# Own tokens' query and short convolution as whole fp32 products, and an earlier low part for each early x slice

## The chip, the cores and the metric

The kernel runs on the 8 cores of one Trainium2 chip, one program with other data on each. The metric is the device time in microseconds of the slowest core for one execution. Two times are compared as medians of runs.

## The reference, cut to what matters

One layer of a decoder, batch 1, 1024 tokens, width 1024, all in float32:

```python
h = RMSNorm(x) * (1 + scale) + shift              # scale, shift, gate = W_ada silu(c) + b_ada
cb, cc, cx, cz, q, k, v, az, qi, ki, wi = split(h @ w_in)    # 9 groups of 512 columns, then 64 and 8
conv = cb * causal_conv3(cc * cx)
score = sum over 8 heads of wi * relu(qi @ layernorm(ki)^T)   # the best 256 keys of each query are kept
attn = softmax(q k^T / 8 - slope * distance, kept keys only) @ v
y = group_rmsnorm([conv, attn]) * gain * silu([cz, az])
out = RMSNorm(x + gate * (y @ w_out)) * final_gain
```

## The kernel before, in words

Each core owns 128 query tokens and computes keys and values for all 1024 tokens itself. x comes turned (the width on the partitions) in 8 slices, and rolled so that the own tokens are the last 128. The engines run five instruction streams written out by hand, which meet in semaphores; no planner orders anything. What sets the order of the work is the order of the text in each engine's block.

**Two kinds of product.** Most products are made of parts: a float32 operand a is held as a high part (rounded to fp32r by ScalarE's copy) and a low part (a minus high, by GpSimd or VectorE), and a product takes three TensorE instructions in fp32r, high by high, high by low, low by high. Where both operands are plain F32 tiles, TensorE takes whole fp32 in one instruction, which the trace shows as two records. The output product (`project_out`, L1415), the turning of the index key by `centre` (L1256) and the transposes (L1223, L1229) are such.

**The ring.** Weights come as slabs of 128x1024 through `ring_raw`, `ring_hi` and `ring_lo`, 5 slots each, in the order of STREAM: k0 k1 qi0-3 k3, az cz cb q (4 each), g0-7 (gate), cc0 cx0 ... cc3 cx3, wo0-2. SyncE's `load` (L373 to L383) waits, for the slab i, until the slab i-5 is used: `w_used`, counted by TensorE, or `gate_added` for the gate's. `slab_high` (L585, ScalarE, recorded as L587) makes the high part after the transfer, `slab_low` (L471, GpSimd, recorded as L474) the low part after that, and TensorE waits for `w_low`. The other five wo slabs go to free places (L434) once the selection is made.

**The own tokens.** `h_own` holds h of the 128 own tokens and 2 tokens ahead of them (130 columns) as low part (index 0) and high part (index 1). `project` (L1212 to L1214) uses it for qi, az, cz, cb and q: 24 fp32r products of 512 columns for each group. `conv_slab(t, a)` (L1362) uses it for a 128-column block of cc (a=0) or cx (a=1): for each of 8 slices of the width one product of 260 columns (high weight, both parts of h, L1373) and one of 130 (low weight, L1374). ScalarE's `conv_copy` (L761) takes both results out of PSUM, GpSimd's `conv_product` adds the two parts (L530), multiplies cc by cx (L533) and clears the halo (L537), `conv_taps` (L548, L552) adds two of the three taps, ScalarE's `conv_started` the third (L793).

**Order of the stages on TensorE.** Index key, k0 and k1 for each x slice as it comes, with the sum of squares of x (L1196) behind slice 5; k2, qi, wi; 8 score products and k3; az, values of blocks 0 and 1, cz, block 2, cb, block 3, q, blocks 4 to 6, the bias row of the values (L1337, L1338, spread by L1343), block 7, turning of q (L1229); then `conv_slab(0,0)`, `(0,1)`, `(1,0)`, logits of head 0 (L1358, L1359), `(1,1)`, logits of head 1; then the loop over heads: `turn_p(h)` (L1223), logits of h+2, for h below 2 both conv slabs of block h+2, and `weigh(h-1)` (L1405). Logits go to one bank, so those of a head wait for the mask of the head before.

**VectorE.** From the last score on it runs a binary search for the 256th score, 32 steps (L992, L995, L996) with other work between them at fixed steps (values' low parts L969, `queries_scaled` L982 behind step 26), and then the tail: ties counted by two scans (L1018 to L1020), L1022, L1024, the low part of the turned query (L900), and L1026, which ends the selection (`selected`). Then come the masks (L1051) and the low parts of the turned weights (L1057).

**GpSimd** has, behind the q slabs, the clearing of `gate_part` (L515), the distances (L517), eight gate additions (L525), the low parts of cc0, cx0, cc1 and cx1, and then conv. ScalarE has slab parts between the values' copies: those of cc0, cx0, cc1, cx1 and cc2 stand ahead of and around the copies of the bias row (L742, L748) and of block 7.

**x slices on VectorE** (L863 to L883): `modulate(0, kt)` (L848) makes a scale row from a slab of w_ada, `scaled_low(kt)` (L860) the low part of a slice, `sum_square(kt)` (L856) adds its squares. The first of them stand in the order scale row 0, scale row 1, low part 0, then for kt = 1 to 4: scale row kt+1, low part kt, squares kt.

## Time and profile before

| | us |
|---|---|
| median of 3 runs (lowest, highest) | 260.8 (259.52, 261.75) |
| the profiled execution | 262.44 |
| its span on core 7, the slowest | 260.6 |
| spans of the eight cores | 254.2 to 260.6 |
| busy on core 7: TensorE, VectorE, GpSimd, ScalarE | 225.1, 192.6, 134.1, 132.5 |

Rows of the trace give times in us from the span's start. PE is TensorE, DVE is VectorE, ACT ScalarE, POOL GpSimd, SPq SyncE's queue. In brackets at the end of a row stands how long the engine had been idle before it and what released it. The granted clock is given as a share of 2.4 GHz, so 0.50 is 1.2 GHz. A TensorE record's duration overlaps the next one's, so the pace is read from the starts.

### The profile page before, as it was taken

To read this page: it belongs to the slowest core of one execution; us is meant where nothing else is said; L and a number is where in the kernel's file an instruction comes from. 1 tells how busy PE (TensorE), PEld (TensorE's weight loads), DVE (VectorE), ACT (ScalarE), POOL (GpSimd) and SP (SyncE) were. 2 spreads that over 40 slices of the span, in tenths; PEclk is the share of its full clock that TensorE was granted. 3 is DMA by queue.
4 is the path that set the end of the run, shared out by engine and by line. 5 is a ranking of instruction groups with operands and counts; after the bars stand their busy time and mean duration, and the time that the engine had idled before them with its cause. 6 is when DMAs were issued, how large, how long until landed. Compare 5 with 4: busy or idle time off the path is not lost.

```text
span 260.6 us, 3131 instructions; the slowest of 8 cores (254.2 to 260.6 us)
## 1 busy us (share of the span) xinstructions
PE 225.1 (86%) x1107; PEld 181.2 (70%) x1107; DVE 192.6 (74%) x335; ACT 132.5 (51%) x184; POOL 134.1 (51%) x133
## 2 busy tenths in 40 slices
PE   4138998996998899999999999986899499999990
PEld 4026886885896578888878788565888497987430
DVE  1169999679555899999999999999834307999125
ACT  5374455175847894194346344545238115577102
POOL 7582000028625559949597749999864817200000
PEclk9858999799999999999999999999579779999996
DMA  6999999979940000751746645773279500400002
GB/s 104 274 338 309 294 313 335 332 255 227 336 162 0 0 3 0 215 190 63 233 121 228 147 179 168 224 196 140 80 188 320 217 3 0 165 1 0 0 0 80
DMA packets 12595, 41.94 MB, mean 161 GB/s; under 512 B 1442, under 2 KB 1442, under 8 KB 12580
## 3 DMA queue, kind: packets, MB, share of 16 engines
q1 hardware_dynamic: 12580, 41.75, 51.6%
q8 instruction: 8, 0.13, 0.2%
q14 instruction: 7, 0.06, 0.1%
HBM read 41.22 MB, written 0.52 MB: 160 GB/s over the span
## 4 chain that ended last, share of the span: by engine, by line
PE 52%; DMA 14%; POOL 10%; DVE 8%; SPq 6%; ACT 5%; issue 3%; DVEq 0%; POOLq 0%
DMA x_in<-xt 8%; POOL late_b L525 8%; PE ps_p L1373 6%; PE ps_p L1415 5%; PE ps_m L1405 5%; PE ps_m L1292 4%; DMA ring_raw<-stream 4%; SPq L389 3%; PE ps_p L1212 2%; PE ps_l L1223 2%; SPq L373 2%; DMA late_b<-gate_bias 2%; PE ps_p L1213 2%; PE ps_p L1214 2%; PE ps_l L1292 2%
## 5 line engine op out<-in xcount | busy, mean ns | idle before, releaser
L474 POOL TENSOR_TENSOR ring_lo<-ring_raw,ring_hi 128x1024 fp32r<-128x1024 f32 x31 | 78.0, 2530 | 66.5 <-ACT ring_hi L587 66.5
L587 ACT ACTIVATE ring_hi<-ring_raw 128x1024 fp32r<-128x1024 f32 x31 | 32.4, 1056 | 20.3 <-DMA ring_raw<-stream 20.3
L992 DVE TENSOR_SCALAR_CACHE_REDUCE over<-score,cand 128x1024 bf16<-128x1024 f32 x25 | 31.9, 1277 | 0.6
L1292 PE MATMUL ps_l<-wv_hi,h_both 128*128 128x512 f32 x96 | 30.2, 389 | 0.0
L1373 PE MATMUL ps_p<-h_own,ring_hi 128*128 128x260 f32 x64 | 22.0, 432 | 6.8 <-POOL ring_lo L474 4.2
L1057 DVE TENSOR_TENSOR pt<-ps_l,pt 128x512 fp32r<-128x512 f32 x16 | 10.3, 684 | 16.6 <-ACT pt L774 16.6
L525 POOL TENSOR_TENSOR late_b<-late_b,ring_raw 128x1024 f32<-128x1024 f32 x8 | 19.5, 2439 | 5.7 <-DMA late_b<-gate_bias 4.7
L1373 PEld LDWEIGHTS ps_p<-h_own,ring_hi 128*128 128x128 f32 x64 | 16.8, 262 | 7.9 <-issue 4.8
L1292 PEld LDWEIGHTS ps_l<-wv_hi,h_both 128*128 128x128 f32 x96 | 18.0, 188 | 3.9
L1292 PE MATMUL ps_l<-wv_lo,h_both 128*128 128x512 f32 x48 | 18.7, 390 | 0.0
L848 DVE CUSTOM_DVE_ANT_0 ada<-ada,ps_m,vec 128x1024 f32<-128x1024 f32 x8 | 10.2, 1279 | 10.9 <-DMA ada<-w_ada 10.9
L1374 PE MATMUL ps_p<-h_own,ring_lo 128*128 128x130 f32 x64 | 17.2, 269 | 0.0
L1374 PEld LDWEIGHTS ps_p<-h_own,ring_lo 128*128 128x128 f32 x64 | 17.0, 266 | 0.1
L1161 PE MATMUL ps_l<-h_both,wki_cat 128*128 128x512 f32 x16 | 7.6, 474 | 10.9 <-DVE h_both L860 10.9
L1405 PEld LDWEIGHTS ps_m<-v_s,pt 128*128 128x128 f32 x128 | 15.2, 192 | 0.5 <-DVE pt L1057 0.2
L1405 PE MATMUL ps_m<-v_s,pt 128*128 128x128 f32 x128 | 15.5, 274 | 0.0
L583 ACT ACTIVATE h_both<-x_in,mod 128x1024 fp32r<-128x1024 f32 x8 | 9.1, 1148 | 12.3 <-DMA x_in<-xt 10.4
L1148 PE MATMUL ps_l<-h_both,ring_hi 128*128 128x512 f32 x32 | 13.3, 415 | 0.2 <-DVE score L961 0.2
L1051 DVE CUSTOM_DVE_ANT_0 logit<-ps_l,score 128x1024 f32<-128x1024 f32 x8 | 9.7, 1216 | 4.9 <-PE ps_l L1359 4.9
L752 ACT ACTIVATE logit<-logit,neg_max 128x1024 f32<-128x1024 f32 x8 | 9.2, 1150 | 7.7 <-DVE neg_max L1051 7.7
L1149 PE MATMUL ps_l<-h_both,ring_hi 128*128 128x512 f32 x32 | 13.0, 405 | 0.0
L774 ACT ACTIVATE pt<-ps_l 128x512 fp32r<-128x512 f32 x16 | 8.7, 592 | 8.4 <-PE ps_l L1223 8.4
(242 smaller groups left out, 588.7 us busy)
## 6 DMA issues: line engine op xcount, KB each, us to landing
ring_raw<-stream SPq DMA_DIRECT2D x42, 512.0 KB, 6.1
ada<-w_ada SPq DMA_DIRECT2D x16, 512.0 KB, 19.1
x_in<-xt SPq DMA_DIRECT2D x8, 512.0 KB, 18.5
wv_raw<-w_v SPq DMA_DIRECT2D x4, 512.0 KB, 9.9
late_b<-stream SPq DMA_DIRECT2D x3, 512.0 KB, 8.6
late_a<-stream SPq DMA_DIRECT2D x2, 512.0 KB, 9.9
k_raw<-w_k SPq DMA_DIRECT2D x1, 512.0 KB, 21.0
late_b<-xo SPq DMA_DIRECT2D x1, 512.0 KB, 3.8
```

The costliest lines, as they stand in the source:

```text
L474: G.tensor_tensor(part(ring_lo, name), part(ring_raw, name), part(ring_hi, name).bitcast(F32), ALU.subtract).then_inc(w_low, 1)
L525: G.tensor_tensor(gate_part, gate_part, part(ring_raw, f"g{k}", k=2, n=HALF), ALU.add).then_inc(gate_added, 1)
L587: A.activation(part(ring_hi, name), part(ring_raw, name), ACT.Copy).then_inc(w_high, 1)
L992: link(V.tensor_scalar(junk[:], score[:], cand[:, 0:1].bitcast(F32), 0.0, ALU.is_ge, ALU.add, accum_out=cnt[:, 0:1]))
L1057: V.tensor_tensor(pt[:, h % 2, 1, cols(half)], ps_l[:, 1, cols(half)], pt[:, h % 2, 0, cols(half)].bitcast(F32), ALU.subtract).then_inc(pt ...
L1148: T.matmul(dst, hi, h_hi[:, kt, cols(half)], start=(kt == 0), stop=False)
L1149: ins = T.matmul(dst, hi, h_lo[:, kt, cols(half)], start=False, stop=False)
L1292: ins = T.matmul(dst, h[:, kt, tok], w[:, kt, :], start=(i == 0), stop=(i == 3 * KT - 1))
L1373: T.matmul(dst, hi[:, kt, :], h_own[:, kt].rearrange("p a n -> p (a n)"), start=(kt == 0), stop=False)
L1374: last = T.matmul(dst[:, 0:CW], lo[:, kt, :], h_own[:, kt, 1, :], start=False, stop=(kt == KT - 1))
L1405: last = T.matmul(dst, pt[:, h % 2, half, kt * P:(kt + 1) * P], v_s[:, kt, h, :], start=(kt == 0 and half == 0), stop=(kt == NT - 1 and ha ...
L1415: last = T.matmul(ps_p[:, half, :], yt[:, kt, :], slab[:, half, :], start=(kt == 0), stop=(kt == KT - 1))
```

## The change

The groups q, cc and cx are no longer split into parts. The own tokens' two parts are added back into one F32 tile (`own_raw`, GpSimd), and q and conv are whole fp32 products of that tile and the raw slab, 8 instructions for q and 8 of 130 columns for each conv slab. ScalarE's and GpSimd's parts of these 12 slabs go, and with them the addition in `conv_product`; `conv_copy` takes 130 columns of each bank. GpSimd's conv order becomes product t, taps t for each t. SyncE's rule for a free slot now reads `w_used` for these slabs as before, with the counting tables adapted. On VectorE the low part of slice 0 stands ahead of scale row 1, and for kt = 1 to 3 the low part of slice kt ahead of scale row kt+1.

```diff
@@ -54,11 +54,12 @@
           + [f"{n}{i}" for n in ("az", "cz", "cb", "q") for i in range(4)] + [f"g{i}" for i in range(KT)]
           + [n for t in range(CT) for n in (f"cc{t}", f"cx{t}")] + [f"wo{i}" for i in range(3)])
 APART = [f"wo{i}" for i in range(3, KT)]
+RAW = ("q", "cc", "cx")
 PLACE = {n: i for i, n in enumerate(STREAM + APART)}
 
-SPLIT = {n: i for i, n in enumerate(n for n in STREAM if n[0] not in "gw")}
-
-USED = {n: i for i, n in enumerate(["k0", "k1"] + [f"qi{i}" for i in range(4)] + ["k2"] + list(SPLIT)[6:])}
+SPLIT = {n: i for i, n in enumerate(n for n in STREAM if n[0] not in "gw" and n[:-1] not in RAW)}
+
+USED = {n: i for i, n in enumerate(["k0", "k1"] + [f"qi{i}" for i in range(4)] + ["k2"] + [n for n in STREAM[PLACE["k3"]:] if n[0] not in "gw"])}
 
 TAKEN = {1: 0, 0: 1, 2: 2, 3: 3}
 
@@ -164,10 +165,11 @@
         rank, neg_dist, equal = rows2(late_a, 4), rows2(late_a, 6), rows2(late_b, 6)
         score2 = score[:].rearrange("p (h n) -> p h n", h=2)
         q_raw = rows2(late_a, 0)
+        own_raw = h_raw[:, :, 0, :]
         conv_t, u, y_a = row(late_a, 1), row(late_a, 2, CT * CW), row(late_a, 3)
         y_sq, y_c, o_raw, tap_out = row(late_a, 0), row(late_a, 4), row(late_a, 5), late_a[:, 3, HALF:HALF + P]
         b_v2, b_v = row(late_a, 3), late_a[:, 5, HALF:S]
-        conv_in = late_b[:, 0:2, 0:4 * CW].rearrange("p t (a c n) -> p t a c n", a=2, c=2)
+        conv_in = late_b[:, 0:2, 0:2 * CW].rearrange("p t (a n) -> p t a n", a=2)
         final_gain, x_own, gate_part, gate_all = (rows2(late_b, r) for r in (0, 2, 4, 6))
         result, scaled, fin_sq = rows2(late_a, 0), rows2(late_a, 2), rows2(late_a, 4)
 
@@ -376,7 +378,7 @@
                 i = PLACE[name]
                 if i >= SLOTS:
                     before = STREAM[i - SLOTS]
-                    if before in SPLIT:
+                    if before[0] != "g":
                         sp.wait_ge(w_used, USED[before] + 1)
                     else:
                         sp.wait_ge(gate_added, int(before[1:]) + 1)
@@ -506,9 +508,11 @@
                 two = slice(2 * i, 2 * i + 2)
                 G.tensor_tensor(wv_lo[:, two, :], wv_raw[:, two, :], wv_hi[:, two, :].bitcast(F32),
                                 ALU.subtract).then_inc(wv_low, 1)
-            for group in ("cz", "cb", "q"):
+            for group in ("cz", "cb"):
                 for i in range(4):
                     slab_low(f"{group}{i}")
+            pool.wait_ge(w_used, USED["cb3"] + 1)
+            G.tensor_tensor(own_raw, h_own[:, :, 1, :].bitcast(F32), h_own[:, :, 0, :].bitcast(F32), ALU.add).then_inc(own_joined, 1)
 
             pool.wait_ge(w_used, USED["k3"] + 1)
             pool.wait_ge(v_mm, NT // 2)
@@ -527,10 +531,7 @@
             def conv_product(t):
 
                 pool.wait_ge(conv_copied, t + 1)
-                G.tensor_tensor(conv_in[:, t % 2, :, 0, :], conv_in[:, t % 2, :, 0, :], conv_in[:, t % 2, :, 1, :],
-                                ALU.add).then_inc(conv_added, 1)
-                pool.wait_ge(conv_added, t + 1)
-                G.tensor_tensor(u[:, t * CW:(t + 1) * CW], conv_in[:, t % 2, 0, 0, :], conv_in[:, t % 2, 1, 0, :],
+                G.tensor_tensor(u[:, t * CW:(t + 1) * CW], conv_in[:, t % 2, 0, :], conv_in[:, t % 2, 1, :],
                                 ALU.mult).then_inc(u_made, 1)
                 pool.wait_ge(u_made, t + 1)
                 before = u[:, t * CW:t * CW + HALO]
@@ -551,20 +552,10 @@
                     dst = conv_t[:, t * P:(t + 1) * P]
                     G.tensor_tensor(dst, dst, tap_out, ALU.add).then_inc(conv_tap, 1)
 
-            for name in ("cc0", "cx0", "cc1", "cx1"):
-                slab_low(name)
-            pool.wait_ge(selected, 1)
-            conv_product(0)
-            slab_low("cc2")
-            conv_product(1)
-            slab_low("cx2")
-            conv_taps(0)
-            slab_low("cc3")
-            slab_low("cx3")
-            conv_taps(1)
-            for t in range(2, CT):
+            for t in range(CT):
                 conv_product(t)
                 conv_taps(t)
+
         @block.scalar
         def _(act):
             A = nc.scalar
@@ -719,12 +710,8 @@
             slab_high("cb2")
             slab_high("cb3")
             value_high(2)
-            slab_high("q0")
             act.wait_ge(w_used, USED["cb3"] + 1)
             A.activation(c_b[:], ps_m[:, 0, :], ACT.Copy).then_inc(cb_copied, 1)
-            slab_high("q1")
-            slab_high("q2")
-            slab_high("q3")
             value_high(3)
             for k in range(4):
                 gate_slab(k)
@@ -735,13 +722,8 @@
             value_high(6)
             for k in range(6, KT):
                 gate_slab(k)
-            slab_high("cc0")
-            slab_high("cx0")
-            slab_high("cc1")
             act.wait_ge(bv_summed, 1)
             A.activation(b_v2[0:2, :], ps_p[0:2, 0, :], ACT.Copy).then_inc(bv_taken, 1)
-            slab_high("cx1")
-            slab_high("cc2")
             value_high(7)
             turned_high(q2, ps_m, q_turned, q_high)
             act.wait_ge(bv_spread, 1)
@@ -757,11 +739,9 @@
                 act.wait_ge(w_used, USED[f"cx{t}"] + 1)
                 if t >= 2:
                     act.wait_ge(u_made, t - 1)
-                src = ps_p[:, :, 0:2 * CW]
-                A.activation(conv_in[:, t % 2].rearrange("p a c n -> p a (c n)"), src, ACT.Copy).then_inc(conv_copied, 1)
+                A.activation(conv_in[:, t % 2], ps_p[:, :, 0:CW], ACT.Copy).then_inc(conv_copied, 1)
 
             conv_copy(0)
-            slab_high("cx2")
             softmax_exp(0)
             conv_copy(1)
             softmax_exp(1)
@@ -798,9 +778,6 @@
                 turned_p_high(h)
                 if 1 <= h < HEADS - 1:
                     softmax_exp(h + 1)
-                if h == 0:
-                    slab_high("cc3")
-                    slab_high("cx3")
                 if h < 2:
                     conv_copy(h + 2)
                 if h < CT:
@@ -865,14 +842,17 @@
             V.tensor_scalar(centre_gain[:], centre_gain[:], vec[:, V_KG:V_KG + 1], None, ALU.mult).then_inc(centre_scaled, 1)
             dve.wait_ge(silu_saved, 1)
             modulate(0, 0, silu_bank)
-            modulate(0, 1, silu_bank)
             scaled_low(0)
             dve.wait_ge(centre_turned, 1)
             V.tensor_scalar(centre[:, 1, :], ps_p[:, 1, 0:HD], 1.0, None, ALU.mult).then_inc(centre_done, 1)
-            for kt in range(1, 5):
+            modulate(0, 1, silu_bank)
+            for kt in range(1, 4):
+                scaled_low(kt)
                 modulate(0, kt + 1, silu_bank)
-                scaled_low(kt)
                 sum_square(kt)
+            modulate(0, 5, silu_bank)
+            scaled_low(4)
+            sum_square(4)
             modulate(0, 6, silu_bank)
             scaled_low(5)
             sum_square(5)
@@ -1327,7 +1307,14 @@
             project("cb", ps_m[:, 0, :])
             value_passes(3)
             pe.wait_ge(v_low, 2)
-            project("q", ps_m[:, 1, :])
+            pe.wait_ge(own_joined, 1)
+            for i in range(4):
+                pe.wait_ge(*loaded(f"q{i}"))
+                for j in range(2):
+                    kt = 2 * i + j
+                    last = T.matmul(ps_m[:, 1, :], own_raw[:, kt, HALO:CW], part(ring_raw, f"q{i}", k=2, n=HALF)[:, j, :],
+                                    start=(kt == 0), stop=(kt == KT - 1))
+                last.then_inc(w_used, 1)
             for t in range(4, 7):
                 value_passes(t)
 
@@ -1366,12 +1353,10 @@
                     pe.wait_ge(*((bv_taken, 1), (bv_copied, 1))[a])
                 else:
                     pe.wait_ge(conv_copied, t)
-                pe.wait_ge(w_low, SPLIT[name] + 1)
-                hi, lo = (part(r, name, k=KT, n=P) for r in (ring_hi, ring_lo))
-                dst = ps_p[:, a, 0:2 * CW]
+                pe.wait_ge(*loaded(name))
+                slab = part(ring_raw, name, k=KT, n=P)
                 for kt in range(KT):
-                    T.matmul(dst, hi[:, kt, :], h_own[:, kt].rearrange("p a n -> p (a n)"), start=(kt == 0), stop=False)
-                    last = T.matmul(dst[:, 0:CW], lo[:, kt, :], h_own[:, kt, 1, :], start=False, stop=(kt == KT - 1))
+                    last = T.matmul(ps_p[:, a, 0:CW], slab[:, kt, :], own_raw[:, kt, :], start=(kt == 0), stop=(kt == KT - 1))
                 last.then_inc(w_used, 1)
 
             conv_slab(0, 0)
```

## Rows read from the trace of the kernel before

**Rows 1.** head of the page: span, instructions, spans of the eight cores
```profile
span 260.6 us, 3131 instructions; the slowest of 8 cores (254.2 to 260.6 us)
```

**Rows 2.** VectorE timeline at the selection: start us, us, engine, line, operation, operands [idle before]
```profile
174.74 3.19 DVE L1020 TENSOR_TENSOR_SCAN late_a<-late_b,late_a 128x512 f32<-128x512 f32 x1
...
178.63 2.55 DVE L1022 SCALAR_TENSOR_TENSOR late_b<-late_a,cnt,late_b 128x1024 f32<-128x1024 f32 x1
...
181.88 2.62 DVE L1024 SCALAR_TENSOR_TENSOR late_a<-score,level,late_b 128x1024 f32<-128x1024 f32 x1
184.53 1.29 DVE L900 TENSOR_TENSOR q<-ps_m,q 128x512 fp32r<-128x512 f32 x2
185.74 2.08 DVE L1026 SCALAR_TENSOR_TENSOR score<-late_a 128x1024 f32<-128x1024 f32 x1
190.57 1.22 DVE L1051 CUSTOM_DVE_ANT_0 logit<-ps_l,score 128x1024 f32<-128x1024 f32 x1 [2.75 <-PE ps_l L1359]
```

**Rows 3.** GpSimd timeline: start us, us, engine, line, operation
```profile
173.58 13.15 POOL L474 TENSOR_TENSOR ring_lo<-ring_raw,ring_hi 128x1024 fp32r<-128x1024 f32 x4
```

**Rows 4.** VectorE and GpSimd timelines in the first 26 us
```profile
19.76 2.68 DVE L860 SCALAR_TENSOR_TENSOR h_both<-x_in,mod,h_both 128x1024 fp32r<-128x1024 f32 x1
...
25.13 1.28 DVE L860 SCALAR_TENSOR_TENSOR h_both<-x_in,mod,h_both 128x1024 fp32r<-128x1024 f32 x1
...
18.97 2.38 POOL L474 TENSOR_TENSOR ring_lo<-ring_raw,ring_hi 128x1024 fp32r<-128x1024 f32 x1
```

**Rows 5.** TensorE timeline: conv products, the waits ahead of them, first weighing
```profile
174.46 1.09 PE L1343 MATMUL ps_p<-late_a,ones 2*128 2x512 f32 x2 [0.73 <-ACT late_a L742]
...
176.99 0.36 PE L1373 MATMUL ps_p<-h_own,ring_hi 128*128 128x260 f32 x1 [0.42 <-POOL ring_lo L474]
...
178.64 0.34 PE L1373 MATMUL ps_p<-h_own,ring_hi 128*128 128x260 f32 x1
...
180.99 0.39 PE L1373 MATMUL ps_p<-h_own,ring_hi 128*128 128x260 f32 x1 [1.95 <-ACT late_a L748]
...
192.75 0.44 PE L1358 MATMUL ps_l<-k_s,q 128*128 128x512 f32 x1
...
205.61 0.56 PE L1373 MATMUL ps_p<-h_own,ring_hi 128*128 128x260 f32 x1 [3.75 <-POOL ring_lo L474]
...
212.09 0.43 PE L1373 MATMUL ps_p<-h_own,ring_hi 128*128 128x260 f32 x1
...
212.42 0.83 PE L1405 MATMUL ps_m<-v_s,pt 128*128 128x128 f32 x6
```

**Rows 6.** ScalarE timeline: a slab part in conv's stage
```profile
177.84 1.06 ACT L587 ACTIVATE ring_hi<-ring_raw 128x1024 fp32r<-128x1024 f32 x1 [1.23 <-DMA ring_raw<-stream]
```

**Rows 7.** windows: length, PE, PEld, DVE, ACT, POOL busy (instructions), clock, DMA share, GB/s
```profile
184.00:190.00 6.00, 5.31 (x22) 4.82 (x22) 3.79 (x4) 1.55 (x2) 4.66 (x5) 0.50 0.28 87
...
206.00:212.00 6.00, 6.00 (x30) 6.00 (x30) 0.00 (x0) 0.00 (x0) 1.78 (x1) 0.50 0.01 3
212.00:230.00 18.00, 18.00 (x135) 16.28 (x134) 13.12 (x32) 10.60 (x20) 7.68 (x18) 0.99 0.17 60
```

**Rows 8.** chain in order of time: two stretches of whole fp32 products
```profile
70.22 1.78 PE ps_l L1256 x16
...
240.07 3.44 PE ps_p L1415 x8
```

**Rows 9.** TensorE timeline: end of cb, first product of q, first after q
```profile
136.86 0.39 PE L1292 MATMUL ps_l<-wv_hi,h_both 128*128 128x512 f32 x1
...
142.30 0.39 PE L1212 MATMUL ps_m<-ring_hi,h_own 128*128 128x512 f32 x1
...
148.09 0.39 PE L1292 MATMUL ps_l<-wv_hi,h_both 128*128 128x512 f32 x1
```

**Rows 10.** TensorE timeline: the sum of squares of x
```profile
43.34 2.06 PE L1196 MATMUL ps_m<-ones,sq 128*128 128x1 f32 x16 [1.08 <-DVE sq L856]
```

**Rows 11.** TensorE timeline of core 6: its first weighing
```profile
205.99 1.95 PE L1405 MATMUL ps_m<-v_s,pt 128*128 128x128 f32 x16
```

More of the change, by code:

```diff
@@ L250, in build @@
         conv_copied = sem("conv_copied")
-        conv_added = sem("conv_added")
         u_made = sem("u_made")
@@ L289, in build @@
         own_low = sem("own_low")
+        own_joined = sem("own_joined")
         k_raw_made = sem("k_raw_made")
```

## Prediction, made before the changed kernel ran

> **What bounds the kernel now.** I read the spans of the cores first, then the waits and timelines of the engines from 100 us on, then the granted clock in windows, and last the first 50 us. Core 7 is the slowest, 260.6 us; the fastest core takes 254.2 us [rows 1]. The profiled execution took 262.44 us, so 1.84 us lie around the span; the median of the runs shown is 260.8 us.
>
> Until 185.74 + 2.08 = 187.8 us [rows 2] VectorE sets the pace. Its binary search for the 256th score runs without a gap worth naming, and then comes a tail of whole-row operations. In that tail the operations with two inputs in SBUF are slow: L1022 takes 2.55 us, L1024 2.62 us, L1026 2.08 us [rows 2]. During all of them GpSimd makes low parts of conv slabs (four in 13.15 us from 173.58 us) [rows 3]. The first 26 us show what such an operation costs with and without a neighbour: L860, also two SBUF inputs and 1024 elements, takes 2.68 us at 19.76 us, beside a GpSimd slab part that runs from 18.97 us, and 1.28 us at 25.13 us, when GpSimd is idle [rows 4].
>
> From 187.8 us to the first weighing (L1405) at 212.42 us TensorE's queue sets the pace, and much of it is waiting or slow clock. The first mask (L1051) starts only at 190.57 us, after 2.75 us of waiting for logits [rows 2]. The logits were queued behind three conv slabs. The second of these had waited 1.95 us for a copy on ScalarE (L748) [rows 5], which stood behind a slab part that itself waited for a transfer [rows 6]. TensorE waited again, 3.75 us, for the low part of cc3, and then ran the 16 product pairs of cc3 and cx3 at clock 0.50, that is 1.2 GHz [rows 5, 7]. After 212 us TensorE is busy in all of the 18 us to 230 us [rows 7]; there is nothing for this change there.
>
> **The change, part by part.**
>
> *Conv products.* A slab was 8 pairs of fp32r products (260 and 130 columns). At the full clock 7 steps take 178.64 - 176.99 = 1.65 us, 0.236 us a pair and 1.9 us a slab. At the half clock 15 steps take 212.09 - 205.61 = 6.48 us, 0.432 us a pair [rows 5]. Now it is 8 whole fp32 products of 130 columns. The trace has no such product. The nearest row is L1256, whole fp32 on 128 columns: 8 products (16 records) in 1.78 us, 0.22 us each [rows 8]. Two more columns in 128 are under 2%. The bounds are 0.20 and 0.25 us. I take 0.225 us, 1.8 us a slab. So TensorE's own work hardly changes; the gain is in what it no longer waits for.
>
> *Query.* 24 fp32r products, with their small waits, took 148.09 - 142.30 = 5.79 us [rows 9]. Now they are 8 whole fp32 products of 512 columns. L1415 is that shape: 8 records are 4 products in 3.44 us, 0.86 us each [rows 8]. So q takes 6.9 us, 1.1 us more. VectorE takes q only behind step 26 of its search, in the order written by hand, and did not wait for it, so the 1.1 us fall on TensorE's arrival at conv, not on VectorE.
>
> *Slab parts.* 12 ScalarE copies (about 1.06 us, rows 6) and 12 GpSimd subtractions (2.4 to 3.3 us, rows 3 and 4) go. The four of q lay beside value products; those of conv are the waits above.
>
> *The join.* One GpSimd addition of 1040 elements is new. Subtractions of 1024 elements take 2.38 us [rows 4] and 13.15/4 = 3.3 us [rows 3]; strided operands could take it to 5 us, twice the first. I take 2.5. It waits for the last cb product, issued at 136.86 us, so it ends about 139.6 us, and q starts at 142.30 us [rows 9]. It is hidden by the value products of block 3, and even 5 us would be. Behind it on GpSimd are the clearing and the eight gate additions. These no longer queue behind four q subtractions, but the transfer of the gate's bias stays behind the ring transfer of g3, which waits for the third q slab: 1 us later or earlier. I keep their end at 173.6 us, where the first conv subtraction began [rows 3]. It is off the path then.
>
> *VectorE's tail.* After 173.6 us GpSimd has only the two short operations of the first conv product until conv's taps. L1022 falls from 2.55 to 1.28, L1024 from 2.62 to 1.28, L1026 from 2.08 to 1.28 us: 3.4 us, with L860 as the price. The bounds are 0 (the slowness is the operations' own) and 5 us (the second scan, L1020, shortens too). The scan's 3.19 us was also measured beside GpSimd [rows 2]; no row shows it alone. I take no gain for it, because 6.2 ns an element is far more than the 2.5 ns that the neighbour leaves to other operations.
> The Trainium skill, "DVE: opcode table, instruction layouts, handler registers and perf-mode slots", Feedback, says that the scan runs at half throughput. By that rule, an estimate, 512 elements alone would be near 1.3 us, and the sum below would have 1.9 us more for VectorE.
>
> *TensorE up to the first logits.* Conv started at 176.99 us after 0.42 us for a low part and, one step before, 0.73 us for the bias row's copy behind slab parts [rows 5]. Both waits go and q's 1.1 us come: 176.9 us. Slab cc0 ends at 178.7. The bias copy, no longer behind the slab part at 177.84 us, is done before that, so cx0 ends at 180.5. The copy of conv's banks on ScalarE follows (0.6 us, an estimate from 1.06 us for 1024 elements, rows 6), then cc1 to 182.9. The low part of the query left VectorE at 184.53 + 1.29 = 185.8 us [rows 2]; less 2.6 us of the tail, 183.2 us. Four logits products at the step of q's (5.79/24 = 0.24 us, rows 9) end at 184.1. The selection ends at 187.8 - 3.4 = 184.4 us, and the first mask starts there: 6.2 us earlier than 190.57. Of this 2.75 us are the wait and 3.4 us the tail.
>
> *From the first mask to the first weighing*, 21.85 us before. What goes: (a) the second logits waited until 192.75 us for cx1 at the half clock [rows 5], though the first mask was over at 190.57 + 1.22 = 191.8; cx1 now runs under that mask, 0.95 us. (b) The wait of 3.75 us for cc3's low part. (c) Cc3 and cx3 took 212.42 - 205.61 = 6.8 us and take 3.7: 3.1 us. Sum 7.8 us. The raw slabs must have landed: cx2 is issued when cc0 is used (178.7), cc3 when cx0 is (180.5), cx3 when cc1 is (182.9); they are wanted at 189, 195 and 196 us. All the five transfers of w_out still wait for the selection, behind them.
>
> *The x slices.* Slice 0's low part no longer waits for the second scale row, so TensorE starts about 3.8 us earlier. But the sum of squares needs the last slice of x, which arrives at the same time. VectorE has the same operations in the last three slices, and TensorE only waits longer than the present 1.08 us ahead of the squares' products (2.06 us) [rows 10]. I take 0. Bounds: 1.4 us gained if the following half-clock stretch goes, 2 us lost if the products of the squares run at the half clock.
>
> **Sum.** 6.2 + 7.8 = 14.0 us. 262.4 - 14.0 = 248.4 us against its own execution. Against the median of the runs the same sum gives 246.8. Terms (a) and (c) are partly what makes core 7 long, so I say 248.0 us. The other cores don't cap it: core 6, whose first weighing starts at 205.99 us [rows 11], comes to about 197.5 by the same chain (its VectorE is a microsecond ahead at most), and its span to 254.2 - 8.5 = 245.7.
>
> **Rivals.**
> 1. The scan shortens as well. VectorE then ends the selection at 182.5, but TensorE's slab cc1 ends at 182.9, so logits end at 183.8 and only 0.6 us come on top: 247.4 us. For it: the scan too has two SBUF inputs. Against it: its time per element.
> 2. The half clock stays for one episode. Before, the clock stood at 0.50 after the wait of 1.95 us (184 to 190 us) and again after that of 3.75 us [rows 5, 7]. Now the largest gap is about 0.6 us. An episode of some 6.5 us as before puts 3.2 us back: 251.6 us.
> 3. VectorE's tail stays slow, since something else than GpSimd slows it. The selection ends at 187.8, 3.4 us late: 251.8 us. Against it: L860's two durations.
> 4. Slower than before. TensorE stays at 1.2 GHz from conv on. Some 20 us of its work between 177 and 198 us and the following 18 us that are fully busy [rows 7] double in part: it decides once more than 14 us of full-clock work run at half speed. With 20 us so it is 268 us. Against it: both stretches of whole fp32 products ran at the full rate (0.22 and 0.86 us) [rows 8].
> 5. The change does not release the path: a raw slab lands late, or GpSimd's taps, now ahead of the second conv product, hold up the copies. A wait of 3 us: 251 us. Taps and product take about 2.6 us and are ready some 3 us before cx3's copy.
>
> **How the numbers follow.** Forecast 0.48; rival 1 0.15; 2 0.14; 3 0.10; 4 0.02; 5 0.09; 0.02 for a case in which several small losses eat the gain. Range: rivals 1, 2, 3 and 5 and the x bounds give 246 to 254; with the difference between the profiled execution and the median below, 244.5 to 253.5 us. About 1% (2.6 us) is what can be told from no change. All cases but the fourth and the last clear it: faster 0.96, same 0.02, slower 0.02.
>
> **What would show it.** Right: L1022 and L1024 near 1.28 us; first mask near 184.4 us; first weighing near 198.3 us; q in 6.9 us; no wait for GpSimd ahead of conv; clock 1.00 from 177 to 212 us; the squares' products near 43.3 us. Wrong: a conv product over 0.25 us at the full clock, a clock of 0.50 between 177 and 198 us, squares later than 44 us, or a new wait on a transfer ahead of cc3.

## The result, and the profile after

The changed kernel takes 248.36 us (median of 4 runs, 247.86 to 249.81); the kernel before, beside it, 261.27 us (259.52 to 262.35). The ratio is 0.9528, with an interval from 0.9477 to 0.958. It was timed twice more, on other chips: 0.9568 (0.9515 to 0.962) and 0.9549 (0.9488 to 0.961). Some executions fall into a slower state of the chip; the medians are over all executions, the ratios over the fast ones alone. The profiled execution took 248.79 us, against 262.44 before. That is 13.65 us less, where the sum of the prediction was 14.0; between the medians it is 12.9 us.

The head of the page after, and shares of the chain that ended last:

```profile
span 246.8 us, 3087 instructions; the slowest of 8 cores (243.5 to 246.8 us)
...
PE 67%; DVE 12%; DMA 9%; SPq 6%; ACT 3%; issue 2%; DVEq 0%
```

Core 2 is the slowest now. The cores lie 3.3 us apart, where they lay 6.4 us apart [rows 1]. GpSimd, which had 10% of the chain before (most of it gate additions, then the low part ahead of cc3), has no share in it. The rows below are those of core 2; line numbers have moved (L1359 is the conv product, L1315 the query, L1390 the weighing, L1031 the mask, L1345 and L1346 the logits, L1176 the squares).

VectorE's tail after, from the timeline (start, duration, engine, line, operation; in brackets the idle time before it and its releaser). It answers to [rows 2]:

```profile
171.16 3.30 DVE L999 TENSOR_TENSOR_SCAN late_a<-late_b 128x512 f32<-128x512 f32 x1
174.49 1.28 DVE L1000 TENSOR_TENSOR_SCAN late_a<-late_b,late_a 128x512 f32<-128x512 f32 x1
...
176.48 1.28 DVE L1002 SCALAR_TENSOR_TENSOR late_b<-late_a,cnt,late_b 128x1024 f32<-128x1024 f32 x1
...
178.46 1.28 DVE L1004 SCALAR_TENSOR_TENSOR late_a<-score,level,late_b 128x1024 f32<-128x1024 f32 x1
179.77 1.29 DVE L880 TENSOR_TENSOR q<-ps_m,q 128x512 fp32r<-128x512 f32 x2
180.97 1.22 DVE L1006 SCALAR_TENSOR_TENSOR score<-late_a 128x1024 f32<-128x1024 f32 x1
184.72 1.23 DVE L1031 CUSTOM_DVE_ANT_0 logit<-ps_l,score 128x1024 f32<-128x1024 f32 x1 [2.53 <-PE ps_l L1346]
```

GpSimd beside it, in its own timeline ([rows 3] before):

```profile
137.70 2.04 POOL L515 TENSOR_TENSOR h_raw<-h_own 128x1040 f32<-128x1040 f32 x1 [1.92 <-PE ps_m L1194]
...
168.16 5.21 POOL L529 TENSOR_TENSOR late_b<-late_b,ring_raw 128x1024 f32<-128x1024 f32 x2 [0.22 <-ACT ring_raw L696]
...
181.62 0.85 POOL L534 TENSOR_TENSOR late_a<-late_b 128x130 f32<-128x130 f32 x1 [8.25 <-ACT late_b L742]
```

Read the two together. GpSimd's gate additions end at 168.16 + 5.21 = 173.4 us. The first scan began beside them and took 3.30 us. The second began 1.1 us after they had ended and took 1.28 us; before it took 3.19 us [rows 2]. L1002, L1004 and L1006 fell in the same way, from 2.55, 2.62 and 2.08 us to 1.28, 1.28 and 1.22. The selection ends at 182.19 us, 5.6 us earlier than before. Then VectorE waits 2.53 us for logits, and the first mask starts at 184.72 us. On this path VectorE had waited before too, 2.75 us [rows 2]; but then three of the eight cores had no wait ahead of the first mask, and now all eight wait, 1.88 to 2.55 us. So TensorE sets the start of the first mask on every core.

TensorE after, from the timeline, answering to [rows 5, 9, 10]:

```profile
42.78 2.90 PE L1176 MATMUL ps_m<-ones,sq 128*128 128x1 f32 x16 [3.60 <-DVE sq L833]
...
142.94 7.03 PE L1315 MATMUL ps_m<-ring_raw,h_raw 128*128 128x512 f32 x16
149.41 0.79 PE L1272 MATMUL ps_l<-wv_hi,h_both 128*128 128x512 f32 x1
...
177.38 3.74 PE L1359 MATMUL ps_p<-h_raw,ring_raw 128*128 128x130 f32 x32
181.59 2.05 PE L1359 MATMUL ps_p<-h_raw,ring_raw 128*128 128x130 f32 x16 [0.48 <-ACT late_b L742]
183.40 0.48 PE L1345 MATMUL ps_l<-k_s,q 128*128 128x512 f32 x1
...
184.19 0.39 PE L1346 MATMUL ps_l<-k_s,q 128*128 128x512 f32 x1
...
195.00 3.73 PE L1359 MATMUL ps_p<-h_raw,ring_raw 128*128 128x130 f32 x32
198.49 1.98 PE L1390 MATMUL ps_m<-v_s,pt 128*128 128x128 f32 x16
```

The chain that ended last gives the same slabs without the overlap of their last record:

```profile
177.54 3.59 PE ps_p L1359 x32
```

Two slabs, 32 records, take 3.59 us, so 1.8 us a slab. Cc3 and cx3 at 195.00 us run at the same pace, behind no wait (the fourth and last pair of conv slabs); before they took 6.8 us behind a wait of 3.75 us [rows 5]. The query's records start at 142.94 and the next work at 149.41 us: 6.47 us, against 5.79 [rows 9].

The windows (length; busy time and count of PE, PEld, DVE, ACT and POOL; granted clock; DMA share; GB/s), where those of before had a clock of 0.50 in two places [rows 7]:

```profile
177.00:184.00 7.00, 6.52 (x56) 6.24 (x55) 5.12 (x6) 1.96 (x4) 1.11 (x2) 1.00 0.41 126
184.00:200.00 16.00, 15.77 (x125) 14.60 (x123) 7.32 (x12) 7.36 (x15) 2.61 (x7) 1.00 0.91 282
200.00:212.00 12.00, 12.00 (x87) 10.47 (x85) 9.17 (x20) 7.36 (x14) 5.98 (x16) 1.00 0.34 122
```

TensorE has the full clock throughout and is busy in 34.3 of these 35 us. On every core the way from the first mask to the first weighing is now 13.77 to 13.80 us; before it was 20.86 to 22.41.

### The profile page after: what moved, and what is told of

Read it like the earlier page. It is cut to its first block, busy times and chain, and to the rows that moved or that the text cites. A ratio compares the mean times of both kernels' runs of the same rounds, so it can differ in the third digit from the quotient of the medians.

```text
span 246.8 us, 3087 instructions; the slowest of 8 cores (243.5 to 246.8 us)
## 1 busy us (share of the span) xinstructions
PE 220.7 (89%) x1099; PEld 174.2 (71%) x1099; DVE 185.6 (75%) x335; ACT 120.0 (49%) x172; POOL 100.9 (41%) x118
## 4 chain that ended last, share of the span: by engine, by line
PE 67%; DVE 12%; DMA 9%; SPq 6%; ACT 3%; issue 2%; DVEq 0%
PE ps_l L1272 13%; DMA x_in<-xt 9%; PE ps_p L1359 6%; PE ps_p L1400 6%; PE ps_m L1272 4%; SPq L391 3%; PE ps_m L1390 3%; PE ps_m L1315 3%; PE ps_p L1192 2%; SPq L375 2%; PE ps_p L1194 2%; PE ps_p L1193 2%; PE ps_l L1128 2%; PE ps_l L1129 2%; PE ps_l L1131 2%
## 5 line engine op out<-in xcount | busy, mean ns | idle before, releaser
L476 POOL TENSOR_TENSOR ring_lo<-ring_raw,ring_hi 128x1024 fp32r<-128x1024 f32 x19 | 45.9, 2425 | 66.3 <-ACT ring_hi L578 66.3
L1272 PE MATMUL ps_l<-wv_hi,h_both 128*128 128x512 f32 x96 | 30.7, 394 | 0.0
L578 ACT ACTIVATE ring_hi<-ring_raw 128x1024 fp32r<-128x1024 f32 x19 | 19.8, 1055 | 10.0 <-DMA ring_raw<-stream 10.0
L1359 PE MATMUL ps_p<-h_raw,ring_raw 128*128 128x130 f32 x128 | 15.2, 276 | 0.5 <-ACT late_b L742 0.5
L1390 PEld LDWEIGHTS ps_m<-v_s,pt 128*128 128x128 f32 x128 | 15.2, 192 | 0.5 <-DVE pt L1037 0.2
L1359 PEld LDWEIGHTS ps_p<-h_raw,ring_raw 128*128 128x128 f32 x128 | 14.9, 191 | 0.9 <-ACT late_b L742 0.7
L1390 PE MATMUL ps_m<-v_s,pt 128*128 128x128 f32 x128 | 15.5, 274 | 0.0
L825 DVE CUSTOM_DVE_ANT_0 ada<-ada,ps_m,vec 128x1024 f32<-128x1024 f32 x8 | 10.2, 1276 | 6.0 <-ACT silu_row L586 4.8
L1128 PE MATMUL ps_l<-h_both,ring_hi 128*128 128x512 f32 x32 | 13.7, 429 | 0.7 <-POOL ring_lo L476 0.5
L837 DVE SCALAR_TENSOR_TENSOR h_both<-x_in,mod,h_both 128x1024 fp32r<-128x1024 f32 x8 | 10.3, 1282 | 4.8 <-ACT h_both L574 4.7
L1131 PE MATMUL ps_l<-h_both,ring_lo 128*128 128x512 f32 x32 | 13.4, 420 | 0.0
L1129 PE MATMUL ps_l<-h_both,ring_hi 128*128 128x512 f32 x32 | 13.4, 419 | 0.0
L1141 PE MATMUL ps_l<-h_both,wki_cat 128*128 128x512 f32 x16 | 8.1, 504 | 5.4 <-DVE h_both L837 5.4
L1031 DVE CUSTOM_DVE_ANT_0 logit<-ps_l,score 128x1024 f32<-128x1024 f32 x8 | 9.7, 1218 | 3.9 <-PE ps_l L1346 3.9
L687 ACT ACTIVATE v_s<-ps_l,root 128x512 fp32r<-128x512 f32 x6 | 4.1, 688 | 17.2 <-PE ps_l L1272 17.2
## 6 DMA issues: line engine op xcount, KB each, us to landing
k_raw<-w_k SPq DMA_DIRECT2D x1, 512.0 KB, 21.4
```

What stands on the lines that cost most here:

```text
L476: G.tensor_tensor(part(ring_lo, name), part(ring_raw, name), part(ring_hi, name).bitcast(F32), ALU.subtract).then_inc(w_low, 1)
L578: A.activation(part(ring_hi, name), part(ring_raw, name), ACT.Copy).then_inc(w_high, 1)
L837: V.scalar_tensor_tensor(h_lo[:, kt, :], x_in[:, kt, :], mod[:, 0, kt:kt + 1], h_hi[:, kt, :].bitcast(F32), ALU.mult, ALU.subtract).then_i ...
L1128: T.matmul(dst, hi, h_hi[:, kt, cols(half)], start=(kt == 0), stop=False)
L1129: ins = T.matmul(dst, hi, h_lo[:, kt, cols(half)], start=False, stop=False)
L1131: ins = T.matmul(dst, lo, h_hi[:, kt, cols(half)], start=False, stop=(kt == KT - 1))
```

## The experiments

The theory was that the time came from three things that go with the slab parts: TensorE's waits for parts, GpSimd as VectorE's neighbour in the tail, and the slow clock behind the waits; that the form of the products gives nothing by itself; and that the x order is worth nothing. The first four ran together on one chip, the next four on another, the last three on a third. Each has its ratio to the kernel before on its chip. The changed kernel itself came first, as a base for the others.

**The changed kernel again** (`a_again`). No edit.

> The changed kernel itself, once more, as the measure for the others of this group. All theories: 247.9 to 249.8 us, ratio to before about 0.953.

249.71 us, ratio 0.9568 (0.9515 to 0.962).

**The x order alone, taken back** (`e1_old_x`).

```diff
             modulate(0, 0, silu_bank)
+            modulate(0, 1, silu_bank)
             scaled_low(0)
...
-            modulate(0, 1, silu_bank)
-            for kt in range(1, 4):
-                scaled_low(kt)
+            for kt in range(1, 5):
                 modulate(0, kt + 1, silu_bank)
+                scaled_low(kt)
```

> The changed kernel with the old order of scale rows and low parts of x on VectorE. Theory (the sum of squares waits for the last x slice, so the x edit is worth nothing): within 0.5 us of the changed kernel. Rival A: the squares' products started up to 2 us earlier on six cores of the changed kernel, so the x edit is worth 1 to 2 us and this kernel is that much slower. Rival B: the longer idle time ahead of the squares costs clock, so this kernel is up to 1 us faster.

249.43 us, ratio 0.957 (0.9523 to 0.9617): the same as with the x edit.

**The x order alone, in the kernel before** (`e2_x_only`). The other half of the pair: all of the change but the x order is undone (RAW empty, the slab parts and old products back).

> The kernel before with only the x edit. Theory: within 0.5 us of before. Rival A: 1 to 2 us faster than before. Rival B: up to 1 us slower.

262.2 us, ratio 1.0016 (0.9975 to 1.0057). Both ways round the x edit is worth nothing that can be measured; the intervals leave about 1 us either way open. Yet something moves in the trace. On the mean of the eight cores the squares' products start at 41.57 us with it and at 42.32 us without (changed kernel and `e1_old_x`), and at 41.51 and 42.19 us in two kernels below that differ in the same way (`e3_q_split`, `e12_q_split_old_x`). This lead is not seen behind them in the changed kernel. Core 0 of either kernel shows how the waits stand, in its timeline; first the changed kernel:

```profile
41.66 1.99 PE L1176 MATMUL ps_m<-ones,sq 128*128 128x1 f32 x16 [1.79 <-DVE sq L833]
...
50.46 1.24 DVE L899 TENSOR_TENSOR h_raw<-x_in,r_all 128x1040 f32<-128x1040 f32 x1 [2.29 <-ACT r_all L608]
```

and `e1_old_x`:

```profile
42.05 1.95 PE L1173 MATMUL ps_m<-ones,sq 128*128 128x1 f32 x16
...
49.29 1.24 DVE L896 TENSOR_TENSOR h_raw<-x_in,r_all 128x1040 f32<-128x1040 f32 x1 [1.19 <-ACT r_all L608]
```

TensorE, having done slice 0 earlier, waits longer for the squares: 1.79 us on this core, where the other kernel shows no wait, and 3.60 us on core 2. There the 16 one-column products then took 2.90 us, at a granted clock of 0.63 from 42.8 to 45.7 us. VectorE's first operation behind them is not earlier with the edit: 50.79 us on the mean of the cores, against 49.73. But the repeats of the changed kernel spread from 50.6 to 51.9 us in this, another kernel with the old order has 50.22, and in the pair of this run the edit has the earlier start, 50.77 us against 51.20 (squares' products at 41.34, against 42.98). So behind the squares even the sign stays open.

**The query split again** (`e3_q_split`). Only cc and cx are whole; q has its parts and 24 products, and the join follows it.

```diff
-RAW = ("q", "cc", "cx")
+RAW = ("cc", "cx")
...
-            for group in ("cz", "cb"):
+            for group in ("cz", "cb", "q"):
...
-            pe.wait_ge(own_joined, 1)
-            for i in range(4):
...
+            project("q", ps_m[:, 1, :])
```

> The changed kernel with the query in fp32r parts again (24 products, ScalarE's and GpSimd's parts back), conv whole, the two parts of the own tokens joined after q. Theory (TensorE's queue bounds the stage since the change, and the fp32 query costs it 6.47 us against 5.8): 0.7 to 1.1 us faster than the changed kernel. Rival (the four parts on GpSimd delay the gate additions, which run into VectorE's tail): no faster, or up to 1 us slower.

247.36 us, ratio 0.951 (0.9445 to 0.9574). The first weighing is at 194.89 us on the mean of the cores, against 196.20 (196.27 in the repeat on this chip): 1.3 us earlier.

**Whole conv products, but the old waits** (`e6_old_waits`). Cc and cx get their high and low parts on ScalarE and GpSimd again, which no product reads; TensorE waits for the low part as before, and multiplies the whole slab. The low part is written over the high part, so the rows name `ring_hi`. GpSimd's work beside VectorE's tail and ScalarE's queue are back with the waits.

```diff
-RAW = ("q", "cc", "cx")
+RAW = ("q",)
...
+            for name in ("cc0", "cx0", "cc1", "cx1"):
+                slab_low(name)
...
-                pe.wait_ge(*loaded(name))
+                pe.wait_ge(w_low, SPLIT[name] + 1)
```

> The changed kernel with conv's products whole as they are, but with ScalarE's and GpSimd's parts of the eight conv slabs made as before, in the old order of both engines, and TensorE waiting for each low part (which goes to the high part's place, so that the raw slab is still there to read). Theory (the gain is the waits, GpSimd's neighbourhood and the clock behind the waits, not the form of the product): within 3 us of the kernel before, 257 to 261 us. Rival (the whole fp32 product is what makes it fast): 248 to 250 us.

258.8 us, ratio 0.9876 (0.9822 to 0.9931). Against the changed kernel's 0.9568 this gives back 3.1% of 262.05, 8.1 us of about 11.3. (The changed kernel did not run on this second chip; 0.9568 is from the first. The last kernel of this chip, below, equals it in time and has 0.9563.) The timeline of its slowest core, 1, shows how:

```profile
181.05 2.02 PE L1379 MATMUL ps_p<-h_raw,ring_raw 128*128 128x130 f32 x16 [1.20 <-POOL ring_hi L476]
184.33 2.02 PE L1379 MATMUL ps_p<-h_raw,ring_raw 128*128 128x130 f32 x16 [1.26 <-POOL ring_hi L476]
...
202.53 6.45 PE L1379 MATMUL ps_p<-h_raw,ring_raw 128*128 128x130 f32 x32 [3.53 <-POOL ring_hi L476]
```

and its window around the last of them:

```profile
202.00:209.00 7.00, 6.47 (x35) 6.50 (x35) 0.00 (x0) 0.00 (x0) 2.68 (x2) 0.57 0.35 143
```

The same 32 records that take 3.73 us in the changed kernel take 6.45 here, after a wait of 3.53 us for a part, at a clock of 0.57. So the form of the product isn't what gains; what went with the parts is. On the mean of the cores the first mask is at 186.5 us and the first weighing at 205.8; the changed kernel has 182.4 and 196.2, the kernel before 187.1 and 208.5. Counted from the first scan, so that it doesn't matter how late an execution was there, the mask comes 3.1 us later than in the changed kernel and the weighing 8.6 us. Of the 5.6 us between the two (19.4 for 13.8), 4.2 are there on cores 0 and 2 as well, which take 18.0 us with a clock of 1.00 from 184 to 209 us. The other six, each with a slower stretch in that time, take 18.9 to 20.3. So on the mean the parts and their waits cost 4.2 us there and the clock behind them 1.4.

This kernel is 3.2 us faster than the one before. In the traces the first weighing is 2.7 us earlier, of which 2.0 lie between mask and weighing, 19.4 us against 21.4. From 184 to 192 us its clock is 1.00 on seven of the eight cores and 0.94 on the other; before it was between 0.51 and 0.83 on five of them. So at least one of the slow stretches is gone with the q parts and the shorter queues. What took it away was not taken apart.

**GpSimd busy in the tail, no wait for it** (`e4_busy_pool`). Four subtractions of 128x1024 on a part of the ring that nobody reads, behind the gate additions. The work is added; nothing waits for its result.

```diff
+            for i in range(4):
+                G.tensor_tensor(ring_hi[:, i, :], ring_hi[:, i, :].bitcast(F32), ring_hi[:, 4, :].bitcast(F32), ALU.subtract)
```

> The changed kernel with four subtractions of 1024 elements on GpSimd, on tiles that nobody needs, where the four conv parts were (behind the last gate addition). Theory: VectorE's tail gets its old durations back (second scan 3.2, L1002 2.55, L1004 2.6 us), the selection ends near 187.6 instead of 182.2 us, the first mask is 2.9 us later than the 184.7 of the changed kernel, and so is the end: 251 to 253 us. Rival A (the tail's slowness is not GpSimd's): durations stay 1.28 us and time stays near 249. Rival B (the longer wait of TensorE also costs clock): 254 to 256 us.

254.42 us, ratio 0.9721 (0.9657 to 0.9786), 1.5% or some 4 us over the changed kernel. The durations are those of the theory, but the time lies in the range of rival B (254 to 256 us), over the theory's 251 to 253. The timelines of its core 1, first GpSimd's:

```profile
172.06 13.11 POOL L532 TENSOR_TENSOR ring_hi<-ring_hi 128x1024 fp32r<-128x1024 f32 x4
```

and VectorE's:

```profile
173.21 3.20 DVE L1003 TENSOR_TENSOR_SCAN late_a<-late_b,late_a 128x512 f32<-128x512 f32 x1
...
177.11 2.54 DVE L1005 SCALAR_TENSOR_TENSOR late_b<-late_a,cnt,late_b 128x1024 f32<-128x1024 f32 x1
...
180.35 2.59 DVE L1007 SCALAR_TENSOR_TENSOR late_a<-score,level,late_b 128x1024 f32<-128x1024 f32 x1
...
186.29 1.23 DVE L1034 CUSTOM_DVE_ANT_0 logit<-ps_l,score 128x1024 f32<-128x1024 f32 x1
```

and TensorE's:

```profile
184.32 0.50 PE L1348 MATMUL ps_l<-k_s,q 128*128 128x512 f32 x1 [2.56 <-DVE q L883]
...
185.54 3.40 PE L1362 MATMUL ps_p<-h_raw,ring_raw 128*128 128x130 f32 x16
```

Here is the neighbour by itself. The second scan is back at 3.2 us, the next two at 2.5 and 2.6 us, as before. The mask has no wait ahead of it: VectorE sets its start again. From the second scan to the mask it is 13.1 us here and 10.2 us in the changed kernel, 2.9 us. The rest goes with the clock: TensorE now waits 2.56 us for VectorE's low part of the query, and from 184 to 192 us the granted clock lies between 0.59 and 0.96 on five of the eight cores (0, 1, 3, 5 and 7), where the changed kernel had 1.00 on all. These five take 14.7 to 15.7 us from mask to weighing, the other three 13.7, as the changed kernel does. On core 1 slab cc1, at 185.54 us, takes 3.40 us for 1.8. On the mean of the cores the clock costs 0.7 us there.

**ScalarE's copies, no wait for them** (`e5_act_copies`). Five copies of 128x1024 at the places of the old high parts, each after its slab has landed, read by nobody.

```diff
+            def slab_copy(name):
+                act.wait_ge(*loaded(name))
+                A.activation(ring_hi[:, PLACE[name] % SLOTS, :], ring_hi[:, PLACE[name] % SLOTS, :].bitcast(F32), ACT.Copy)
...
+            for n in ("cc0", "cx0", "cc1"):
+                slab_copy(n)
...
+            slab_copy("cx1")
+            slab_copy("cc2")
```

> The changed kernel with five copies of 1024 elements on ScalarE where the parts of cc0, cx0, cc1, cx1 and cc2 stood, each waiting for its slab's transfer as before, but with nobody waiting for what it writes. Theory: the copy of the value bias (L730) comes near 180.9 instead of 178.1 us, TensorE waits about 1.8 us ahead of cx0, and the time is 1.8 us longer; 3 us more if the clock falls after this wait. Rival (ScalarE's queue did not matter): no difference.

253.14 us, ratio 0.9655 (0.9602 to 0.9708): 0.9%, 2.3 us, over the changed kernel, with intervals that overlap a little. The traces are clearer: counted from the first scan, mask and weighing both come 1.7 us later on the mean of the cores, near the 1.8 of the theory. The timelines of its core 2, first ScalarE's:

```profile
178.02 1.06 ACT L582 ACTIVATE ring_hi<-ring_hi 128x1024 fp32r<-128x1024 f32 x1 [1.10 <-DMA ring_raw<-stream]
...
180.50 0.61 ACT L738 ACTIVATE late_a<-ps_p 128x512 f32<-128x512 f32 x1
```

and TensorE's:

```profile
181.17 2.05 PE L1367 MATMUL ps_p<-h_raw,ring_raw 128*128 128x130 f32 x16 [1.61 <-ACT late_a L738]
```

The copy of the bias row stands behind a copy that waits for a transfer, and starts at 180.50 us. In the changed kernel, by ScalarE's timeline, it is at 178.11:

```profile
178.11 0.60 ACT L730 ACTIVATE late_a<-ps_p 128x512 f32<-128x512 f32 x1
```

TensorE waits 1.61 us for it ahead of cx0. So a useless copy costs not its 1.06 us but its place in a queue, ahead of something that is wanted. The clock did not fall behind this wait: from 184 to 192 us it is 1.00 on seven cores and 0.98 on the eighth.

**Logits ahead of the third slab** (`e8_logits_first`). If the first mask waits for logits, what is an earlier mask worth?

```diff
-            conv_slab(1, 0)
...
+            conv_slab(1, 0)
```

(The call goes from ahead of the logits of head 0 to behind them.)

> The changed kernel with the logits of head 0 ahead of conv slab cc1 on TensorE. The first mask then starts near 182.4 instead of 184.7 us. Theory (TensorE's queue bounds the stage, all its work up to the first weighing stays): at most 0.6 us faster, the wait of 0.5 us for ScalarE's copy ahead of cc1. Rival (the chain from mask to mask bounds the stage): up to 2.3 us faster.

249.95 us, ratio 0.9563 (0.9504 to 0.9622), the same as the changed kernel. On the mean of the cores the mask moves 1.0 us ahead, to 181.38 us, although this execution was 1.1 us later as a whole (first scan at 170.08 us, against 169.00). The first weighing is at 196.96, against 196.20: set against the first scan, the mask gained 2.1 us and the weighing 0.3. TensorE, on the slowest core, now has conv where it had logits:

```profile
183.84 0.40 PE L1346 MATMUL ps_l<-k_s,q 128*128 128x512 f32 x1
184.07 3.74 PE L1359 MATMUL ps_p<-h_raw,ring_raw 128*128 128x130 f32 x32
187.56 0.48 PE L1345 MATMUL ps_l<-k_s,q 128*128 128x512 f32 x1
```

The second logits come at 187.56 us, as both slabs of block 1 now stand ahead of them. An earlier mask only moves the wait: TensorE's work up to the weighing is the same, and it is what sets the end.

**The query once more.** The two kernels of 247.36 and 249.71 us have intervals that overlap, so the changed kernel (`a_third`), the one with q split (`e3_again`) and one with q split and the old x order (`e12_q_split_old_x`, the edits of `e3_q_split` and `e1_old_x` together) ran on a third chip.

> The changed kernel, the measure for the other two on this chip: ratio to before 0.953 to 0.957.

> The version with q in fp32r parts and conv whole, a second time. Theory (TensorE's queue bounds, q whole costs 0.7 to 1.1 us): 0.3 to 0.5% under the changed kernel; the first time it was 0.6%. Rival (the first difference was noise): no difference.

> Q in fp32r parts, conv whole, and the old order of the x slices. Theory (the x edit starts the squares some 0.8 us earlier but the longer idle time ahead of them lowers the clock, and the reciprocal root row reaches VectorE about 1.1 us later): VectorE's h_raw product starts near 49.7 instead of 50.8 us, and the whole is 0.5 to 1 us faster than e3_again. Rival (VectorE catches up behind it): no difference in the time.

| kernel | us | ratio | interval |
|---|---|---|---|
| changed kernel | 249.59 | 0.9549 | 0.9488 to 0.961 |
| q split | 248.88 | 0.9525 | 0.9466 to 0.9584 |
| q split, old x order | 248.9 | 0.9533 | 0.9481 to 0.9585 |

In the traces q split gives a microsecond or more each time: the mean first weighing is at 195.44 and 194.78 us, against 197.23 for the changed kernel on this chip. Counted from the first scan, q split alone gives 1.1 us on either chip. In the times it is 0.2 to 0.6%, with intervals that overlap on both chips. That it is faster than the changed kernel is likely and not shown.

## Why the prediction came out

**The result.** 248.0 us was said, with 244.5 to 253.5; it is 248.36. The sum can be checked from slowest core to slowest core. First mask: 190.57 to 184.72, 5.85 us for the predicted 6.2. Mask to first weighing: 21.85 to 13.77, 8.08 us for 7.8. Together 13.93 for 14.0; from the first weighing to the end it is 48.2 us before and 48.3 after. The mean over the eight cores moved less, 4.7 and 7.6 us, together 12.3: core 7 of the profiled execution had been longer than the others, as the prediction said when it took 248.0 us and not 246.8, the median less its sum. The size of that allowance, 1.2 us, was judged and not worked out; that it fitted so well is in part luck.

**Conv products**: 0.225 us said, 0.224 measured (3.59 us for 16). The row of the 128-column product [rows 8] was the right one to go by. **Query**: 6.9 us said, 6.47 measured; the pace is 0.81 us a product where [rows 8] had 0.86. **Join**: 2.5 us said, 2.04 measured, hidden as said; it ends at 139.74 us where 139.6 was said. **Gate additions**: 173.6 said, 173.4.

**Waits and clock.** No wait for GpSimd is left ahead of conv, and the clock is 1.00 from 177 to 212 us on every core. `e6_old_waits` shows that what went with conv's parts carried most of the gain: with the parts and their waits back and whole products kept, 8.1 of 11.3 us are lost. The larger share is the waits and VectorE's tail; the slow clock, which came back on six of the eight cores, is 1.4 us of it. Rivals 2, 3 and 4 are out, and so is rival 5: ahead of conv's products stands no wait for a transfer. The largest gap, 0.48 us for ScalarE's copy, had been seen coming (0.6 us allowed).

**VectorE's tail: one step missed.** L1002, L1004 and L1006 fell to 1.28, 1.28 and 1.22 us as said. But "I take no gain for it", of the second scan, was wrong: it fell from 3.19 to 1.28 us. This was the first step of rival 1. The rule of the Trainium skill named there ("DVE: opcode table, instruction layouts, handler registers and perf-mode slots", Feedback), that the scan runs at half throughput, stood behind an estimate of about 1.3 us; the trace agrees, with 1.28 us alone for 512 elements, what L1002 takes for 1024. The argument against it, that 6.2 ns an element was far more than the neighbour leaves to others, took the neighbour's price as a rate. Core 0 of the changed kernel shows that it is the neighbour's: there the gate additions were still running when the second scan began, by GpSimd's timeline

```profile
152.21 21.22 POOL L529 TENSOR_TENSOR late_b<-late_b,ring_raw 128x1024 f32<-128x1024 f32 x8 [9.00 <-DMA late_b<-gate_bias]
```

and by VectorE's

```profile
167.95 3.29 DVE L999 TENSOR_TENSOR_SCAN late_a<-late_b 128x512 f32<-128x512 f32 x1
171.28 3.23 DVE L1000 TENSOR_TENSOR_SCAN late_a<-late_b,late_a 128x512 f32<-128x512 f32 x1
```

The ends say more than the durations. The second scan ends at 174.51 us, 1.08 us after the additions (173.43). The first scan of core 2 ends at 174.46, 1.09 us after them (173.37). L1026 before ended at 187.82, 1.09 us after GpSimd's last subtraction (186.73) [rows 2, 3]; the subtractions lay beside its first microsecond only, not beside all of it as the prediction had it. These three lay beside GpSimd's operation for 2.15, 2.21 and 0.99 us; at a rate, what is left behind it would differ. So the price looks like a wait for the end of the neighbour's operation, and then the operation's own time. No experiment varied this; it is read from the traces alone.

**Why the miss cost little.** VectorE was done at 182.19 us, 2.2 us ahead of the predicted 184.4. But TensorE was some 0.5 us later than worked out: conv from 177.38 (said 176.9), logits ended at 184.6 (said 184.1). So the mask came at 184.72, and VectorE's 2.5 us turned into a wait. Rival 1 had said that only 0.6 us would come on top, since TensorE is next; it was 0.5 us late itself, and nothing came. The number for the first mask was right within 0.3 us although the reason for it, VectorE, was not the one that set it. `e8_logits_first` shows the bound directly. `e4_busy_pool` shows the other side: with the tail slow, 4 us are lost; rival 3 had priced it at 3.4, without the clock.

**The x slices: right sum, wrong working.** The value 0 fits two experiments, as far as their intervals tell, about 1 us either way. But "squares' products near 43.3 us" at the same time was wrong: they start 0.7 us earlier on the mean (42.32 to 41.57 us), so the order on VectorE did let the squares go ahead. The stated loss, products at the half clock after a longer wait, is on core 2 (2.90 us for 2.06 [rows 10]) and core 3 (3.57 us), but not on core 0 (1.99 us). The length of the wait doesn't tell the two apart: core 3 had waited 1.93 us, core 0 1.79, and core 6, after 3.67 us, took only 2.22.

**Not settled.** Which part of the change gives the 3.2 us that `e6_old_waits` keeps (q's parts, the addition that GpSimd no longer makes and the shorter copies all differ); whether q split is faster. A kernel with only the query whole was not tried: the joined tile takes the place of a tile that the split conv needs, so there was no room for both.

## What to carry to other kernels

Operand splitting for a narrow product (130 columns here) costs TensorE the same as one whole fp32 product, 1.8 to 1.9 us a slab, and puts two engines' work and two waits ahead of it; for 512 columns the split is faster on TensorE (5.79 us, against 6.47), and perhaps worth keeping where its parts lie beside other work: the traces of `e3_q_split` and `e3_again` say so, the times don't settle it. Before pricing a change that empties GpSimd, look what VectorE runs beside it: the same operations cost 2.5 us with it and 1.3 us without. And when a step gets faster, ask which engine is next: here VectorE gained 2 us more than was foreseen, and TensorE's queue took all of it.

## What the runs showed of the hardware

- A scan of 512 fp32 elements takes 1.28 us with GpSimd idle and 3.19 to 3.31 us beside a GpSimd operation on SBUF tiles. The two-input operations of 1024 elements go from 1.28 to between 2.53 and 2.63 us. `e4_busy_pool` shows it with work that no one waits for.
- A VectorE operation that began beside GpSimd's last one ended 1.1 us after it, whether it had lain beside it for 0.99, 2.15 or 2.21 us. It cost a wait, not a rate, as far as these rows tell.
- TensorE's pace in whole fp32 is 0.224 us for 130 columns and 0.81 us for 512, at a clock of 1.00.
- Five copies on ScalarE that nobody reads, 1.06 us each, made the first weighing 1.7 us later and the whole 2.3 us longer (intervals overlap), through what stood behind them.
- The slow clock behind a wait came on some cores and not on others of one execution: in `e6_old_waits` cores 0 and 2 kept 1.00 through waits of 3.5 us, and core 1 had 0.57 behind one of 3.53 us.
